# Memory of two- and three-tile cores laid out at its real size, with five and four more landing buffers for weights

## The chip, the cores and the metric

The kernel runs on the 8 cores of one Trainium2 chip. The metric is device time in microseconds, that of the slowest core. The cores share nothing in the program: each computes its own rows of the output and reads all the weights by itself. Three runs of the kernel before gave 848.76, 851.79 and 863.09 us; the median is 851.79.

## What is computed

One step of a decoder layer in float32: an input projection into queries, keys, values, a pooling input and two gates; stick-breaking attention; a pooling branch of trailing means; a gated merge, an output projection and a SwiGLU. It runs on a prompt of 512 tokens and on 8 requests of 4 new tokens each, which also see 2048 cached tokens in 16 pages of 128.

```python
D_MODEL, SEQ, DEC_BATCH, DEC_SEQ, PAST_LEN, PAGE_SIZE = 2048, 512, 8, 4, 2048, 128
N_HEADS, HEAD_DIM, POOL_WIDTH, D_FF = 16, 64, 1024, 5632

def stick_breaking(q, k, v, sb_bias, q_pos, k_pos):
    z = einsum('bthd,bshd->bhts', q, k) * HEAD_DIM ** -0.5 + sb_bias
    causal = k_pos[None, :] < q_pos[:, None]
    log_keep = where(causal, log_sigmoid(-z), 0.0)
    after = cumsum(log_keep, axis=3, reverse=True) - log_keep
    a = exp(where(causal, log_sigmoid(z) + after, -inf))
    return einsum('bhts,bshd->bthd', a, v)

q, k, v, u, g_attn, g_pool = split(rms_norm(x) @ w_in)        # q, k normed per head
a = stick_breaking(q, k, v, ...) @ w_attn_proj                # cached keys ahead, for the requests
h = x + (sigmoid(g_attn) * a + sigmoid(g_pool) * pool_branch(u)) @ w_out
gate, up = split(rms_norm(h) @ w_gate_up)
y = h + (silu(gate) * up) @ w_down
```

## The kernel before

**Roles.** The prompt's tokens are dealt to eight cores (`DEAL`). Seven cores hold 64 rows or so each; they are called few4, few3 and few2 after the number of 128-token tiles whose keys and values they need (4, 3 or 2), and one core ("many") holds the first tokens. A few2 core has two of the requests, few3 and many have one, few4 has none. Core 0 is many; cores 1, 6 and 7 are few3; cores 2 and 4 are few2; cores 3 and 5 are few4. Tile names in the profile begin with few or many.

**Weight stream.** Each core reads all weights in 444 chunks of 128 x 1024 floats (512 KB), in one order that is the same for every role (`STREAM`); a chunk's number in it is called its place, from 0. Places 0 to 87 hold the first two key/value blocks (the keys) among other projections; places 88 to 119 the last two (the values), with the two blocks of the pooling input among the first half of them. Places 112 to 119 are eight value chunks on end. Place 120 on is what follows: gates, pooling, attention projection (`B_ATTN`), output projection (`B_OUT`), SwiGLU, down projection.

**Landing buffers.** SyncE's queue (SP) issues one DMA a chunk, in order of place (`load`, L694), each into a buffer called raw. Before it issues place n it waits on the semaphore `used` until TensorE is done with the chunk that was in that buffer before (`HELD_BY`). The distance back to that chunk is the number of chunks that can be on their way or waiting at once. Which buffers exist is decided in `Role.ring` by a list of spans: for each buffer, the place after whose use its memory is first free, and the last place that it may hold. Many buffers lie under memory that is needed for something else at another time: under cached pages, under key and value memory (`kT`, `v`), under the split inputs `xb_hi` and `xb_lo` (the "x" buffers). The planner gives each place the buffer that came free first. Three of the buffers (the "pool" ones) also wait for the pooled input (L688) and for a store of `u_new`; the first into value memory wait for the store of the new values (`v_stored`). The SP queue is in order, so whatever waits there holds all later chunks.

**Attention.** During the value chunks (places 88 to 119) the cores with requests also do attention. TensorE scores queries against keys (L865 for the prompt, L878 for cached keys), ScalarE and VectorE make weights of the scores, TensorE turns them (L894) and applies them to values (L911, L937); small steps of this stand between the weight products at fixed ticks. GpSimd (POOL) gathers the cached pages by indirect DMA (L1704), a page of 512 KB at a time, 64 of them on a few2 core, two groups of pages ahead for each of keys and values. In the key and value blocks the weights are split into a high and a low part (ScalarE L1016, VectorE L1325), three places ahead of TensorE in the value chunks. The eight L758 products that close a key/value chunk are those of the new tokens.

**Memory.** `kT`, `v` and the x buffers of all few cores are laid out for four tiles (`SPACE` = 512 tokens), although few3 and few2 fill three and two of them. For few2, whose `xb` are already at 264 columns, the cached pages of its second request lie behind them. The attention weights of a few core (`hold`) are written into the second halves of `v` and `kT`.

Of the kernel before, what the change touches and what calls it, by code (L numbers as in the profile page):

```python
# [8 lines left out]
F32 = mybir.dt.float32  # L9
# [7 lines left out]
P = 128  # L17
# [3 lines left out]
NT = 4  # L21
# [122 lines left out]
class Role:  # L144
# [5 lines left out]
    def __init__(s, name, own, seq, requests, halves, every, held, raw, parts, ahead, ahead_v):  # L150
# [13 lines left out]
        s.SPACE = TOKENS if halves else s.SEQ  # L164
        s.X_WIDTH = s.SPACE + NT if requests < 2 else s.TOK
# [57 lines left out]
    def ring(s):  # L223
# [3 lines left out]
        x_read = lambda at: STREAM.index((KV, KV_BLOCKS - 1, min(at // (4 * s.X_WIDTH), KD - 1) // KC))  # L227
        x_free = lambda part, j: x_read(j * X_PLACE + 4 * KC * COL - 1 + (0 if part == 0 or s.X_WIDTH == TOKENS + NT else KD * 4 * s.X_WIDTH))
# [13 lines left out]
        if s.HALVES:  # L242
            spans = {
                "base": base,

                "early": [(-1, K_END if s.REQ else always)] * (IN_PAGES - 1) + [(-1, K_END)] + [(KV_LAST[0], K_END)] * IN_V + [(-1, s.GP_IN_FROM - 1)],
                "parts": [(KV_LAST[-1], always)] * (2 * s.PARTS),

                "x": ([(x_free(0, j), (s.X_OWN_FROM if j < 2 else s.H_FROM) - 1) for j in range(4)]
                      + [(max(x_free(1, j), pages_used[1], samples_turned) if s.REQ > 1 else x_free(1, j), always) for j in range(4)]),  # L250
                "pages": ([(pages_used[0], always)] * 2 + [(pages_used[1], always)] * 2 if s.REQ else []) + [(turned(PROMPT, s.P_UNITS - 1), always)],

                "pool": [(pooled, LAST[B_ATTN] - 1), (pooled, LAST[B_OUT] - 1), (pooled, always)],
                "soft": [(samples_turned, always)],

                "kT": [(values_used[1], min(T_AFTER) - 1), (values_used[1], LAST[B_OUT] - 1)] + [(n, always) for n in keys_used],
                "v": [(values_used[0], always)] * 2 + [(values_used[1], always)] * 2,
                "vs": [(behind(APPLY_NEW), always)],
                "q": [(scored(PROMPT, s.P_UNITS - 1), always), (LAST[B_POOL - 1], always)],
            }  # L260
# [120 lines left out]
class Memory:  # L381


    def __init__(self, nc, s):
# [77 lines left out]
        if not s.HALVES:  # L462
# [15 lines left out]
        (self.kT, self.v, self.kTs, self.vs), (self.x_raw,), after, under_v, more_pair, in_kT = region(  # L478
            (("kT", [P, PAIRS, s.SPACE], F32), ("v", [P, 2, s.SPACE // P, COL], F32), ("kTs", [P, PAIRS, max(s.NS, NT)], F32),
# [13 lines left out]
        if s.HALVES:  # L493
            two_tiles = X_PLACE
            padded = lambda name: [spec for i, here in enumerate(landing(4))
                                   for spec in (here, pad(f"{name}{i}", two_tiles - 4 * KC * COL))]
            rest = 4 * two_tiles - 2 * 4 * D
            x_parts, x_late, (self.x_own, _, self.h, _, self.act_x, _, self.y) = region(
                x_parts, padded("hi") + gates + [pad("gates", rest)] + padded("lo") + merged[:2],
# [3 lines left out]
            if more:  # L503
# [5 lines left out]
                         + in_u[:3] + in_u[4:] + in_kT + late_kv + after_q + after_xq)  # L509
            self.kc, self.vc, self.z_p, self.sum_p = at_pages  # L510
            self.hold = [self.v[:, 1, i, :] for i in range(4)] + [self.kT[:, i, :] for i in range(4)]
# [24 lines left out]
def build(nc, a, o):  # L536
    with ExitStack() as ctx, nc.psum_tensor("ps", [P, 8, COL], F32) as ps:
# [28 lines left out]
        total_zeroed, own_made, total_made, stats_made, var_made, rooted, rstd_made = (  # L566
            sem("total_zeroed"), sem("own_made"), sem("total_made"), sem("stats_made"), sem("var_made"), sem("rooted"),
# [10 lines left out]
        q_zeroed = sem("q_zeroed")  # L578
# [14 lines left out]
        low_kept, joined, gate_scaled, attn_gated, h_made = (  # L593
            sem("low_kept"), sem("joined"), sem("gate_scaled"), sem("attn_gated"), sem("h_made"))
        pool_gated, mixed_made = sem("pool_gated"), sem("mixed_made")
        h_squared, var2_made, rooted2, rstd2_made = (
            sem("h_squared"), sem("var2_made"), sem("rooted2"), sem("rstd2_made"))
# [3 lines left out]
        def programs(s):  # L601
# [73 lines left out]
            def sync(sp):  # L675
                def load(n):
# [3 lines left out]
                    if first and group == "v":  # L680
                        sp.wait_ge(v_stored[index // 2], 16)
# [41 lines left out]
            def tensor(pe):  # L723
# [82 lines left out]
                def sums_of_squares():  # L806

                    pe.wait_ge(const_in, 16)
                    pe.wait_ge(total_made, 1)
# [201 lines left out]
            def scalar(act):  # L1011
# [106 lines left out]
                def place_unit(n):  # L1118
# [9 lines left out]
                    act.wait_ge(q_zeroed, 1 + s.REQ)  # L1128
# [113 lines left out]
                def root2():  # L1242
                    act.wait_ge(var2_made, 1)
                    nc.scalar.activation(mem.root2[0:s.ROWS, :], mem.var2[0:s.ROWS, :], ACT.Sqrt, scale=1.0 / D,
                                         bias=mem.c(C_EPS, s.ROWS)).then_inc(rooted2, 1)
# [76 lines left out]
            def vector(dve):  # L1322
# [234 lines left out]
                def rstd2():  # L1557
                    dve.wait_ge(rooted2, 1)
# [113 lines left out]
            def gpsimd(pool):  # L1672
# [12 lines left out]
                for zeroed in (mem.total, mem.total_s, mem.total_o):  # L1685
                    nc.gpsimd.memset(zeroed[:, :], 0.0).then_inc(total_zeroed, 1)
                pool.wait_ge(total_zeroed, 3)
# [7 lines left out]
                op.then_inc(total_made, 1)  # L1695
                for q in range(s.REQ):
                    nc.gpsimd.memset(mem.qs[q][:, :, :], 0.0).then_inc(q_zeroed, 1)
                nc.gpsimd.memset(mem.qblk[:, :, :], 0.0).then_inc(q_zeroed, 1)
# [205 lines left out]
```

## Time and profile before

| | |
|---|---|
| runs of the kernel before | 848.76, 851.79, 863.09 us |
| profiled execution, its own time | 847.12 us |
| span of its slowest core, core 4 (few2) | 845.3 us, 8164 instructions |
| TensorE busy | 627.7 us, 74% |
| VectorE, ScalarE, GpSimd busy | 25%, 22%, 11% |
| bytes moved by core 4's DMA engines | 272.08 MB, mean 322 GB/s |
| of these by SP's queue / by GpSimd's queue | 237.00 MB / 34.39 MB |

"DMA share" is the mean busy share of the core's 16 DMA engines in a stretch; 1.00 is busy throughout (rounding takes it to 1.03 here and there). A wait is put down to what ended it. A DMA row's time in the chain of waits runs from its issue to its landing. Where a row of the time line merges several instructions, it has the start of the first, the time to the end of the last, and their number.

### The profile page before, as it was taken

The page shows a single profiled execution, that of the slowest core. Times are in us where ns is not written, and L with a number is a line of the kernel's source. Part 1 is how long each engine was busy: PE and PEld are TensorE (multiplying, and loading weights), DVE is VectorE, ACT ScalarE, POOL GpSimd, SP SyncE. Part 2 cuts the span into 40 slices and gives each one's busy share as a digit, 9 for nine tenths or more (in the row PEclk, how much of TensorE's full clock was granted, in tenths as well). Part 3 has the DMA queues.
Part 4 walks back from the last instruction along what each step waited for, and adds up shares of the span by engine and source line. Part 5 has one row for each costly group of instructions (what it writes and reads, how often), then busy time and mean ns, then how long its engine had stood idle before and what let it go on. Part 6 is the DMA issues. An engine that isn't in the chain of part 4 may idle for free.

```text
span 845.3 us, 8164 instructions; the slowest of 8 cores (807.1 to 845.3 us)
## 1 busy us (share of the span) xinstructions
PE 627.7 (74%) x3144; PEld 225.1 (27%) x3144; DVE 208.5 (25%) x373; ACT 186.8 (22%) x360; POOL 97.0 (11%) x117
## 2 busy tenths in 40 slices
PE   1889899878787667964898677676667676766785
PEld 1434344444444334421231111111111111111110
DVE  2521612465566274306120000000000000000000
ACT  2411412455555334240121010100010110000000
POOL 2520000052453443100000000000000000000000
PEclk9899899999898888986899999999999999999998
DMA  4999999869898799899999999999999999999995
GB/s 136 320 336 333 340 358 340 275 237 354 305 337 340 245 337 370 300 312 354 321 334 332 331 339 326 334 334 331 330 335 333 326 346 325 342 328 335 352 412 200
DMA packets 76775, 272.08 MB, mean 322 GB/s; under 512 B 8785, under 2 KB 10961, under 8 KB 76592
## 3 DMA queue, kind: packets, MB, share of 16 engines
q1 hardware_dynamic: 67024, 237.00, 83.0%
q0 software_dynamic: 9696, 34.39, 11.5%
q8 instruction: 29, 0.48, 0.2%
q14 instruction: 26, 0.21, 0.1%
HBM read 270.22 MB, written 1.23 MB: 321 GB/s over the span
## 4 chain that ended last, share of the span: by engine, by line
DMA 60%; PE 21%; DVE 5%; issue 5%; SPq 3%; ACT 3%; POOL 1%; another core or an unknown queue 1%; DVEq 0%; ACTq 0%
DMA few_raw<-weights 53%; PE ps L726 8%; PE ps L793 8%; DMA few_x_own<-x_own 3%; DMA few_psc<-pool_scale 2%; DMA few_vc_b<-cache_v,few_index_v 2%; SPq L694 2%; PE ps L937 1%; PE ps L758 1%; ACT few_w_hi L1016 1%; PE ps L878 1%; DVE few_w_lo L1325 1%; SPq L700 1%; DVE few_sum_s L1484 0%
## 5 line engine op out<-in xcount | busy, mean ns | idle before, releaser
L793 PE MATMUL ps<-few_raw,few_h_x 128*64 128x512 f32 x704 | 188.3, 620 | 76.6 <-DMA few_raw<-weights 76.2
L793 PE MATMUL ps<-few_raw,few_act_x 128*64 128x512 f32 x352 | 94.9, 617 | 34.1 <-DMA few_raw<-weights 33.7
L793 PEld LDWEIGHTS ps<-few_raw,few_h_x 128*64 128x64 f32 x704 | 36.3, 135 | 219.0 <-DMA few_raw<-weights 211.3
L726 PE MATMUL ps<-few_w_hi,few_xb_hi 128*128 128x512 f32 (+1 forms) x146 | 69.5, 476 | 28.1 <-DVE few_w_lo L1325 28.1
L793 PE MATMUL ps<-few_raw,few_xq 128*64 128x512 f32 x320 | 74.8, 605 | 0.4 <-DMA few_raw<-weights 0.4
L1325 DVE TENSOR_TENSOR few_w_lo<-few_raw,few_w_hi 128x1024 fp32r<-128x1024 f32 x41 | 50.3, 1229 | 96.8 <-ACT few_w_hi L1016 96.7
L726 PE MATMUL ps<-few_w_hi,few_xb_lo 128*128 128x512 f32 (+1 forms) x146 | 63.5, 435 | 0.0
L726 PE MATMUL ps<-few_w_lo,few_xb_hi 128*128 128x512 f32 (+1 forms) x146 | 63.1, 432 | 0.0
L1016 ACT CAST few_w_hi<-few_raw 128x1024 fp32r<-128x1024 f32 x41 | 42.7, 1042 | 80.8 <-DMA few_raw<-weights 66.9
L793 PEld LDWEIGHTS ps<-few_raw,few_act_x 128*64 128x64 f32 x352 | 17.4, 134 | 110.8 <-DMA few_raw<-weights 110.8
L726 PEld LDWEIGHTS ps<-few_w_hi,few_xb_hi 128*128 128x128 f32 (+1 forms) x146 | 29.6, 203 | 55.1 <-DVE few_w_lo L1325 35.6
L1390 DVE TENSOR_TENSOR few_silu<-ps,few_silu 64x512 f32<-64x512 f32 x15 | 10.2, 682 | 122.3 <-ACT few_silu L1064 122.3
L1390 DVE TENSOR_TENSOR few_hid<-ps,few_hid 64x512 f32<-64x512 f32 x11 | 7.5, 683 | 127.0 <-ACT few_hid L1064 127.0
L1390 DVE TENSOR_TENSOR few_y<-ps,few_y 64x512 f32<-64x512 f32 x4 | 2.7, 682 | 123.7 <-ACT few_y L1064 123.7
L726 PEld LDWEIGHTS ps<-few_w_lo,few_xb_hi 128*128 128x128 f32 (+1 forms) x146 | 30.2, 207 | 8.5 <-issue 0.4
L793 PEld LDWEIGHTS ps<-few_raw,few_xq 128*64 128x64 f32 x320 | 20.9, 137 | 41.5 <-issue 40.1
L726 PEld LDWEIGHTS ps<-few_w_hi,few_xb_lo 128*128 128x128 f32 (+1 forms) x146 | 30.1, 206 | 5.5 <-issue 0.2
L1064 ACT ACTIVATE few_hid<-ps 64x512 f32<-64x512 f32 x11 | 6.5, 593 | 111.2 <-PE ps L793 111.2
L793 PE MATMUL ps<-few_raw,few_mix_x 128*64 128x512 f32 x128 | 31.1, 639 | 0.0
L1064 ACT ACTIVATE few_y<-ps 64x512 f32<-64x512 f32 x4 | 2.4, 593 | 121.1 <-PE ps L793 121.1
L1064 ACT ACTIVATE few_silu<-ps 64x512 f32<-64x512 f32 x15 | 8.9, 593 | 67.9 <-PE ps L793 67.9
L1704 POOL DMA_INDIRECT few_kc<-cache_k,few_index_k x16 | 17.4, 1090 | 41.2 <-PE ps L878 38.5
(181 smaller groups left out, 562.1 us busy)
## 6 DMA issues: line engine op xcount, KB each, us to landing
few_raw<-weights SPq DMA_DIRECT2D x444, 512.0 KB, 18.4
few_x_raw<-xT SPq DMA_DIRECT2D x8, 264.0 KB, 12.5
few_psc<-pool_scale SPq DMA_DIRECT2D x1, 512.0 KB, 20.0
few_x_own<-x_own SPq DMA_DIRECT2D x1, 512.0 KB, 23.2
y<-few_y SPq DMA_DIRECT2D x4, 128.0 KB, 11.6
few_const<-const SPq DMA_DIRECT2D x1, 340.5 KB, 11.1
few_kc<-cache_k,few_index_k POOLq DMA_INDIRECT x16
few_kc_b<-cache_k,few_index_k POOLq DMA_INDIRECT x16
```

The lines of the kernel that those rows point to most:

```text
L694: sp.dma_start(raw(n)[:, :, :].rearrange("p k c -> p (k c)"), a["weights"][n]).then_inc(loaded[s.SLOT[n]], 16)
L700: sp.dma_start(mem.x_raw[:, KC * i:KC * i + KC, :], a["xT"][:, KC * i:KC * i + KC, 0:s.TOK]).then_inc(x_in[i], 16)
L726: mm = nc.tensor.matmul(out, x, w[:, k, :], start=start and i == 0, stop=stop and i == 2)
L758: mm = nc.tensor.matmul(ps[at:at + s.NS, S_KV, KV_COLS], mem.xq[:, KC * j + k, 0:s.NS], raw(n)[:, k, cols], start=j == 0, stop=last)
L793: mm = nc.tensor.matmul(bank(i)[k * s.ROWS:(k + 1) * s.ROWS, :], operand(i)[:, at, 0:s.ROWS], raw(n)[:, k, :], start=j == 0, stop=kt >= BL ...
L878: mm = nc.tensor.matmul(z[at:at + 32, :], mem.qs[s.request_of(u)][:, p, :], keys, start=p < 4, stop=p >= 4)
L937: mm = nc.tensor.matmul(S[at:at + 32, :], mem.samples[part % s.REQ][2][:, b * P + at:b * P + at + 32], values[:, :, j * P:(j + 1) * P], st ...
L1016: nc.scalar.copy(hi(n)[:, :, :], raw(n)[:, :, :]).then_inc(hi_made, 1)
L1064: nc.scalar.activation(to, bank(i)[rows, :], ACT.Copy, scale=scale).then_inc(*((low_kept, 1) if s.HALVES else (bank_free[BANK_OF[i]], 1)))
L1325: nc.vector.tensor_tensor(lo(n)[:, :, :], raw(n)[:, :, :], hi(n)[:, :, :].bitcast(F32), ALU.subtract).then_inc(lo_made, 1)
L1390: op = nc.vector.tensor_tensor(to, src, to, ALU.add)
L1704: pool.indirect_dma_start(pages_of(part, of_keys)[:, places(part).start + j, :], None, a[cache], bass.IndirectOffsetOnAxis(index[:, i:i + ...
```

## The change

For roles with two requests (few2, `COMPACT`) the key and value memory shrinks to two tiles; the space that comes free takes the attention weights (`hold`, until now in the empty halves) and two landing buffers that are free from the start to the end. For all few roles `xb` is as wide as the tokens it holds (few3: 388 columns, was 516; few4: 512, was 516; few2 stays at 264), and the room behind it, up to the 16 tiles' size that is set aside, is filled with landing buffers (`SPARE`): 3 for few2, 4 for few3, none for few4. These are free from the start until `psc` is loaded there, so they take places up to 119 or 118. In all few2 has 50 buffers instead of 47, few3 52 instead of 48: few2's key and value memory, which gave eight late buffers, now gives six (two each in `kT`, `v` and `hold`). Some semaphores are merged; nothing waits for more or less by that. The instructions of the engines are the same ones in the same order; the buffers of the SP queue's loads differ, and with them what each load waits for.

```diff
-        s.SPACE = TOKENS if halves else s.SEQ
-        s.X_WIDTH = s.SPACE + NT if requests < 2 else s.TOK
+        s.COMPACT = requests > 1
+        s.SPACE = TOKENS if halves and not s.COMPACT else s.SEQ
+        s.X_WIDTH = -(-s.TOK // 4) * 4
+        s.X_END = 2 * KD * 4 * s.X_WIDTH + 4 * s.COMPACT * (2 * held * GP * AW + 3 * GP * PAGE)
+        s.SPARE = (16 * X_PLACE - s.X_END) // (4 * KC * COL) if halves else 0
...
-                "kT": [(values_used[1], min(T_AFTER) - 1), (values_used[1], LAST[B_OUT] - 1)] + [(n, always) for n in keys_used],
-                "v": [(values_used[0], always)] * 2 + [(values_used[1], always)] * 2,
+                "kT": ([(keys_used[1], min(T_AFTER) - 1), (keys_used[1], LAST[B_OUT] - 1)] if s.COMPACT else
+                       [(values_used[1], min(T_AFTER) - 1), (values_used[1], LAST[B_OUT] - 1)] + [(n, always) for n in keys_used]),
+                "v": [(values_used[half], always) for half in range(2) for _ in range(2 - s.COMPACT)],
+                "hold": [(n, always) for n in values_used] + [(-1, always)] * 2 if s.COMPACT else [],
...
+                "spare": [(-1, s.PSC_FROM - 1)] * s.SPARE,
...
-                        sp.wait_ge(v_stored[index // 2], 16)
+                        sp.wait_ge(v_stored[index // (2 - s.COMPACT)], 16)
...
-            self.hold = [self.v[:, 1, i, :] for i in range(4)] + [self.kT[:, i, :] for i in range(4)]
+            self.hold = ([under_vs[0][:, i, :] for i in range(PAIRS)] if s.COMPACT else
+                         [self.v[:, 1, i, :] for i in range(4)] + [self.kT[:, i, :] for i in range(4)])
```

What the planner makes of it on the SP queue of a few2 core, at two places. A name such as few2_raw0 is a landing buffer; the number behind it only names the allocation. First, places 92 to 98, at the start of the value chunks; before:

```order
L694 DMA few2_raw0_325<-weights 128x1024 [waits used]
L694 DMA few2_raw1_326<-weights 128x1024 [waits used]
L694 DMA few2_raw2_327<-weights 128x1024 [waits used]
L694 DMA few2_raw3_328<-weights 128x1024 [waits used]
L694 DMA few2_raw4_329<-weights 128x1024 [waits used]
L694 DMA few2_raw0_325<-weights 128x1024 [waits used]
L694 DMA few2_raw1_326<-weights 128x1024 [waits used]
```

and of the change, places 92 to 102:

```order
L707 DMA few2_raw36_435<-weights 128x1024 [waits used]
L707 DMA few2_raw37_436<-weights 128x1024 [waits used]
L707 DMA few2_raw39_456<-weights 128x1024 [waits used]
L707 DMA few2_raw40_457<-weights 128x1024 [waits used]
L707 DMA few2_raw41_458<-weights 128x1024 [waits used]
L707 DMA few2_raw0_331<-weights 128x1024 [waits used]
L707 DMA few2_raw1_332<-weights 128x1024 [waits used]
L707 DMA few2_raw2_333<-weights 128x1024 [waits used]
L707 DMA few2_raw3_334<-weights 128x1024 [waits used]
L707 DMA few2_raw4_335<-weights 128x1024 [waits used]
L707 DMA few2_raw36_435<-weights 128x1024 [waits used]
```

A cycle of five buffers (raw0 to raw4) has become one of ten: raw36 and raw37 are the two beside `hold`, raw39 to raw41 the three behind `xb`. Place n waited for the use of place n-5, and now for that of n-10.

Second, places 118 to 128, where the value chunks end; before:

```order
L694 DMA few2_raw32_423<-weights 128x1024 [waits used]
L694 DMA few2_raw34_425<-weights 128x1024 [waits used,v_stored0]
L694 DMA few2_raw35_426<-weights 128x1024 [waits used,v_stored0]
L694 DMA few2_raw1_326<-weights 128x1024 [waits used]
L694 DMA few2_raw39_447<-weights 128x1024 [waits used]
L694 DMA few2_raw26_411<-weights 128x1024 [waits used,pool_step,u_stored]
L694 DMA few2_raw27_412<-weights 128x1024 [waits used,pool_step,u_stored]
L694 DMA few2_raw28_413<-weights 128x1024 [waits used,pool_step,u_stored]
L694 DMA few2_raw2_327<-weights 128x1024 [waits used]
L694 DMA few2_raw3_328<-weights 128x1024 [waits used]
L694 DMA few2_raw40_449<-weights 128x1024 [waits used]
```

and of the change:

```order
L707 DMA few2_raw1_332<-weights 128x1024 [waits used]
L707 DMA few2_raw2_333<-weights 128x1024 [waits used]
L707 DMA few2_raw3_334<-weights 128x1024 [waits used]
L707 DMA few2_raw4_335<-weights 128x1024 [waits used]
L707 DMA few2_raw32_431<-weights 128x1024 [waits used,v_stored0]
L707 DMA few2_raw34_433<-weights 128x1024 [waits used]
L707 DMA few2_raw36_435<-weights 128x1024 [waits used]
L707 DMA few2_raw42_459<-weights 128x1024 [waits used]
L707 DMA few2_raw26_417<-weights 128x1024 [waits used,pool_step,u_stored]
L707 DMA few2_raw27_418<-weights 128x1024 [waits used,pool_step,u_stored]
L707 DMA few2_raw28_419<-weights 128x1024 [waits used,pool_step,u_stored]
```

Before, the late buffers (raw32 in `kT`, raw34 and raw35 in `v`, raw39 in `xb`, raw26 to raw28 where the pooling input lies) come in from place 118 on, beside raw0 to raw4. Now the cycle of ten runs on to place 121 without raw36, raw37 and raw39 to raw41 being due, then one buffer in `v`, one in `hold` and one in `xb` come in; the three that wait for the pooled input moved from places 123 to 125 to places 126 to 128. Worked out from the planner's list of spans, the highest place that may be issued once TensorE is done with a value chunk is:

| done with place | 111 | 112 | 113 | 114 | 115 | 116 | 117 | 118 | 119 |
|---|---|---|---|---|---|---|---|---|---|
| before, may issue to | 116 | 120 | 125 | 126 | 128 | 131 | 136 | 138 | 150 |
| change, may issue to | 121 | 124 | 129 | 129 | 130 | 133 | 138 | 140 | 152 |

For few3 the same two rows, from "done with 111" to "done with 119", are 117, 123, 129, 132, 135, 138, 142, 144, 150 before and 121, 125, 129, 130, 132, 134, 140, 143, 151 with the change. `psc` (512 KB, L708) goes into the queue after place 151 on few2, and after place 153 with the change.

## Rows read from the trace of the kernel before

**Rows 1.** Spans of the cores and their mean granted TensorE clock
```profile
core 0: 826.8 us, clock 0.960
...
core 2: 842.7 us, clock 0.954
...
core 4: 845.3 us, clock 0.946
core 5: 809.9 us, clock 0.983
...
core 7: 832.8 us, clock 0.976
```

**Rows 2.** Core 4's chain that ended last, shares of the span by engine
```profile
DMA 60%; PE 21%; DVE 5%; issue 5%; SPq 3%; ACT 3%; POOL 1%; another core or an unknown queue 1%; DVEq 0%; ACTq 0%
```

**Rows 3.** Core 4 by stretch: busy us of engines, PE clock, DMA share, GB/s
```profile
20.00:160.00 140.00, 127.61 (x611) 60.80 (x610) 42.94 (x65) 39.28 (x66) 18.74 (x34) 0.94 1.00 339
160.00:360.00 200.00, 155.85 (x1184) 86.37 (x1182) 109.61 (x225) 94.43 (x204) 74.37 (x73) 0.91 0.87 308
360.00:800.00 440.00, 310.92 (x1236) 70.70 (x1232) 49.53 (x74) 46.70 (x81) 0.00 (x0) 0.97 1.01 333
800.00:820.00 20.00, 16.84 (x64) 3.17 (x64) 1.36 (x2) 0.59 (x1) 0.00 (x0) 1.00 1.03 411
```

**Rows 4.** Core 4 where its DMA engines idle, same columns
```profile
160.00:180.00 20.00, 16.12 (x84) 8.78 (x81) 17.19 (x25) 13.34 (x27) 4.21 (x5) 1.00 0.54 175
...
335.00:340.00 5.00, 3.93 (x27) 2.46 (x26) 1.50 (x6) 1.82 (x5) 0.74 (x1) 0.77 0.85 280
340.00:345.00 5.00, 5.00 (x39) 3.03 (x41) 2.15 (x4) 2.00 (x4) 1.14 (x2) 1.00 0.69 249
```

**Rows 5.** Core 4's time line, SP queue: start us, us to the last, chunks issued
```profile
287.02 2.66 SPq L694 DMA_DIRECT2D few_raw<-weights  x4
...
296.95 0.81 SPq L694 DMA_DIRECT2D few_raw<-weights  x2
...
306.67 4.56 SPq L694 DMA_DIRECT2D few_raw<-weights  x4
...
321.06 1.50 SPq L694 DMA_DIRECT2D few_raw<-weights  x2
...
326.96 1.47 SPq L694 DMA_DIRECT2D few_raw<-weights  x3
...
341.17 4.92 SPq L694 DMA_DIRECT2D few_raw<-weights  x7
```

**Rows 6.** Core 4's time line, TensorE, end of value chunks 112 and 119
```profile
286.34 0.62 PE L758 MATMUL ps<-few_raw,few_xq 128*8 128x256 f32 x8
...
350.24 0.62 PE L758 MATMUL ps<-few_raw,few_xq 128*8 128x256 f32 x8
```

**Rows 7.** Core 4's time line, GpSimd, the first gather
```profile
178.65 1.97 POOL L1704 DMA_INDIRECT few_kc<-cache_k,few_index_k  x1 [0.30 <-issue]
```

**Rows 8.** Core 4, who waited for all its gathers (L1704): us, times
```profile
  PE ps L878: 3.0, 1
  PE ps L937: 1.1, 1
```

**Rows 9.** Core 4's cached-key scores, one request's: ns min/median/max, first and last start
```profile
L878 PE MATMUL ps<-few_kc,few_qs x128: 376/379/636, 193.9 to 324.4; 128*32 128x256 f32 x128
```

**Rows 10.** Core 4's chain of waits in order of time: start us, us, what
```profile
321.79 15.97 DMA few_vc_b<-cache_v,few_index_v
...
362.10 20.05 DMA few_psc<-pool_scale
```

**Rows 11.** Core 5 (few4) by stretch, columns as in rows 3
```profile
160.00:180.00 20.00, 20.00 (x88) 11.23 (x87) 1.91 (x2) 3.02 (x4) 0.00 (x0) 1.00 0.64 234
...
800.00:805.00 5.00, 1.51 (x7) 0.20 (x4) 1.37 (x2) 0.59 (x1) 0.00 (x0) 1.00 0.09 25
```

**Rows 12.** Core 4, what ended ScalarE's idle time before L1016, 160 to 345 us
```profile
  DMA few_raw<-weights: 6.3, 6
```

More of the change, by code:

```diff
@@ L225, in ring, with x_free @@
         always = PLACES
-        x_read = lambda at: STREAM.index((KV, KV_BLOCKS - 1, min(at // (4 * s.X_WIDTH), KD - 1) // KC))
-        x_free = lambda part, j: x_read(j * X_PLACE + 4 * KC * COL - 1 + (0 if part == 0 or s.X_WIDTH == TOKENS + NT else KD * 4 * s.X_WIDTH))
+        def x_free(at):
+            tiles = [kt for half in range(2) for kt in range(KD)
+                     if at < (half * KD + kt + 1) * 4 * s.X_WIDTH and (half * KD + kt) * 4 * s.X_WIDTH < at + 4 * KC * COL]
+            return STREAM.index((KV, KV_BLOCKS - 1, max(tiles, default=0) // KC))
         behind = lambda tick: PLACE_OF[tick] + (not s.within(tick))
@@ L247, in ring @@
                 "parts": [(KV_LAST[-1], always)] * (2 * s.PARTS),
-                "x": ([(x_free(0, j), (s.X_OWN_FROM if j < 2 else s.H_FROM) - 1) for j in range(4)]
-                      + [(max(x_free(1, j), pages_used[1], samples_turned) if s.REQ > 1 else x_free(1, j), always) for j in range(4)]),
+                "x": ([(x_free(j * X_PLACE), (s.X_OWN_FROM if j < 2 else s.H_FROM) - 1) for j in range(4)]
+                      + [(max(x_free((8 + j) * X_PLACE), pages_used[1], samples_turned) if s.COMPACT else x_free((8 + j) * X_PLACE),
+                          always) for j in range(4)]),
                 "pages": ([(pages_used[0], always)] * 2 + [(pages_used[1], always)] * 2 if s.REQ else []) + [(turned(PROMPT, s.P_UNITS - 1), always)],
@@ L477, in __init__ @@
         in_kT = landing(2) if s.HALVES else [pad("sample", 148192 - 148064)] + landing(4)
-        (self.kT, self.v, self.kTs, self.vs), (self.x_raw,), after, under_v, more_pair, in_kT = region(
-            (("kT", [P, PAIRS, s.SPACE], F32), ("v", [P, 2, s.SPACE // P, COL], F32), ("kTs", [P, PAIRS, max(s.NS, NT)], F32),
+        under_vs = [("hold", [P, PAIRS, s.SEQ], F32), pad("hold", 2 * 4 * KC * COL)] if s.COMPACT else []
+        (self.kT, self.v, *under_vs, self.kTs, self.vs), (self.x_raw,), after, under_v, more_pair, in_kT = region(
+            (("kT", [P, PAIRS, s.SPACE], F32), ("v", [P, 2, s.SPACE // P, COL], F32), *under_vs, ("kTs", [P, PAIRS, max(s.NS, NT)], F32),
              ("vs", [S_TILE + max(s.NS, NT), AW], F32)),
@@ L494, in __init__ @@
             two_tiles = X_PLACE
+            spare = landing(s.SPARE)
             padded = lambda name: [spec for i, here in enumerate(landing(4))
@@ L592, in build @@
         psc_in, x_own_in = sem("psc_in"), sem("x_own_in")
-        low_kept, joined, gate_scaled, attn_gated, h_made = (
-            sem("low_kept"), sem("joined"), sem("gate_scaled"), sem("attn_gated"), sem("h_made"))
+        low_kept, gate_scaled, attn_gated, h_made = (
+            sem("low_kept"), sem("gate_scaled"), sem("attn_gated"), sem("h_made"))
         pool_gated, mixed_made = sem("pool_gated"), sem("mixed_made")
-        h_squared, var2_made, rooted2, rstd2_made = (
-            sem("h_squared"), sem("var2_made"), sem("rooted2"), sem("rstd2_made"))
+        h_squared, var2_made, rstd2_made = (
+            sem("h_squared"), sem("var2_made"), sem("rstd2_made"))
         silu_made, hidden_made, y_made = sem("silu_made"), sem("hidden_made"), sem("y_made")
```

30 lines of the change are left out of this document (15 added, 15 removed).

## The prediction

> **What bounds the kernel now.** I read the spans of the cores first [rows 1]. The two few2 cores end last, core 4 at 845.3 us and core 2 at 842.7; the next is core 7 (few3) at 832.8, then core 0 (many) at 826.8. So the metric is made by few2, and nothing that a few3 core gains counts, until few2 has come down by 12.5 us.
>
> The chain that ended last on core 4 is DMA for 60% and TensorE for 21% [rows 2]. The stretches say which DMA, and when [rows 3]. From 20 to 160 us the 16 DMA engines are busy throughout (share 1.00, 339 GB/s). From 160 to 360 us, the value chunks with attention, the share is 0.87: 200 x 0.13 = 26 us of idle DMA. From 360 to 800 us it is 1.01 again, at 333 GB/s. In that last stretch TensorE is busy for 311 of 440 us, that is, it waits for weights. So a few2 core takes as long as its bytes need, plus the time that its DMA engines stand idle between 160 and 360 us, plus a short start and tail. More buffers can only pay by taking idle DMA time out of that stretch, and only what is still ahead when the last idle time there is over counts.
>
> The idle has two main parts here [rows 4]. Between 160 and 180 us the share is 0.54, which is 9.2 us idle: the ring shrinks from 14 places back to 5 as the pages take their memory, and SP has to wait until TensorE has used what was read ahead. The last is between 335 and 345 us: 0.75 + 1.55 = 2.3 us. In between there are smaller ones, each while SP waits for a chunk to be used. TensorE itself doesn't lack weights there: in 185 us ScalarE's split waits 6.3 us for them in all, six times [rows 12], and it runs three places ahead. Attention's own chain sets that pace.
>
> **The change part by part.** *A chunk's price.* 524,288 B at 339 GB/s is 1.55 us, at 333 GB/s 1.57 us. After 800 us core 4 moves 411 GB/s [rows 3], since from about 801 us core 5 moves almost nothing (share 0.09, 25 GB/s [rows 11]). A chunk that has been read before then shortens what is left at the end, so it is worth 1.28 us, and not 1.57.
>
> *Places 0 to 87.* The ring grows from 11 or 15 places to 16 or 20. The DMA engines are already busy throughout [rows 3], so this gives nothing; what covers it is that queue of chunks under way.
>
> *Start of the value chunks.* Place 92 now waits for place 82 and not for 87 (the first excerpt of the order). Five chunks more are issued into the hole at 160 to 180 us. They need 5 x 1.55 = 7.7 us of the 9.2 us that are idle, so they fit. Core 5 has share 0.64 in the same stretch [rows 11], so it doesn't compete for much. From here on core 4 is five chunks ahead.
>
> *In the value chunks* both rings step by one place for each place that TensorE uses. Each load leaves at the same event as before, five places further on. The DMA traffic, its idle time and its contention with the gathers stay as they are, and the lead stays five.
>
> *End of the value chunks.* Here the lead shrinks. SP's bursts in the time line [rows 5] are the steps of the ring before: 4 chunks at 287.0 us, 2 at 297.0, 4 from 306.7 to 311 (three after the pooled input, one after chunk 114), 2 at 321.1, 3 at 327.0, and 5 at 341.2 with 2 more at 345.1. They reach places 120, 122, 126, 128, 131, 136 and 138, which is what the planner's list gives. The end of chunk 112 stands at 286.34 + 0.62 us, and chunk 119 ends at 350.9 us [rows 6]. By the same list the change reaches 124, 125, 129, 130, 133, 138 and 140. So the lead goes from five to 4, 3, 3, 2, 2, 2 and 2: before, `kT` and `v` brought buffers late which now are in use from the start or gone, and `hold` takes their place only in part. DMA runs out at the last limit that binds, place 131 at 335 to 341 us before, place 133 with the change. From 341 us on the share is 1.0 up to the end. The lead that counts is two chunks, worth 2 x 1.28 = 2.6 us.
>
> *Gathers.* TensorE waits for a gather only twice, 3.0 and 1.1 us [rows 8], both late: a gather issued at 321.79 us needs 15.97 us to land [rows 10], among weight chunks. From 306.7 to 327 us the change issues 4 + 0 + 1 + 3 = 8 chunks where 9 are issued now, 1.5 us of traffic less. The end of the value chunks comes earlier by something between 0 and 4.1 us; I take 1.0 us, near the low end, since it is one chunk fewer. It counts fully, as the DMA engines then wait for that end.
>
> *Later.* For places 165 to 180 the ring is one place shorter (30 instead of 31). TensorE stands still there for `psc`, 20.05 us from its issue at 362.10 us [rows 10]. `psc` goes in two places later and the queue is two chunks ahead, so it lands at the same time. I cost it at nothing; what covers it is some four to seven chunks still queued when TensorE goes on at about 392 us. Without that cover it would cost up to the two chunks gained.
>
> *Few3 cores* get four chunks ahead early. By their list they fall to 4 behind before after place 116 (134 against 138). At worst that is 4 x 1.57 = 6.3 us, 839.1 us for core 7, still less than few2.
>
> **Sum.** 845.3 - 2.6 - 1.0 = 841.7 us of span. The profiled execution took 847.1 us, 1.8 us more than its span, so 843.5 us. The median of the runs is 4.7 us over that execution; on that scale the forecast is 851.8 - 3.6 = 848.2 us.
>
> **The rivals.**
>
> *The lead of five stays.* If something else than the ring held SP back at 321 to 341 us, or the last idle hole were filled, five chunks count: 6.4 us, with the 1.0 us 844.4. For it speaks the large hole at 160 us. Against it, the bursts fall exactly on the steps of the list.
>
> *Nothing is left.* If the shorter ring after place 164 lets DMA run dry while TensorE waits for `psc`, the two chunks are given back: 851.8 us. For it: the ring is full at that point. Against: the queue holds four chunks or more, 6 us, when TensorE starts again.
>
> *Slower, through the gathers.* The five extra chunks are in the queue just before the first gathers. The first is issued at 178.65 us [rows 7] and needed at 193.9 us [rows 9], 15.2 us later. If it took the 15.97 us of the late one, and the second page of the pair, issued some 2.2 us behind it, as long, the scores would start 2.9 us late and all of the value chunks with them. If the late waits doubled too, that is 4.1 us more. The sum is 7.0 - 2.6 = 4.4 us slower, 856.2 us. It decides once waits for gathers grow by more than 2.6 us. Against it: the five chunks need 7.7 us from 160 us on and should be through by about 178 us, when the gathers start; after that the traffic is that of before.
>
> The Trainium skill bears on this one, in DMA: Bandwidth & Descriptors, section Queues, rings and completion order: each DMA engine takes packets in turn from the rows that have work. By that rule a gather would get half of the engines however many weights are queued, so the first pair would need about 4 x 1.55 = 6.2 us, the scores would start on time, and the sum would lose nothing. The row of 15.97 us is longer than that rule alone would make it, with up to eight gathers issued in one string before it, so I keep the rival.
>
> The HBM Reference of the Trainium skill, section Specifications (TRN2), gives each of two cores that share a stack about 358 GB/s. Priced with that alone, a chunk is worth an estimated 1.46 us and two are 2.9 us; the row of 411 GB/s after core 5 has ended gives 2.6.
>
> *Another core decides.* Core 7 would have to lose 9 us; its worst is 6.3.
>
> **Numbers.** The forecast's mechanism (two chunks and up to a few us from the gathers; 846.5 to 850 us) gets 0.5, the lead of five 0.15, nothing left 0.15, slower 0.15, another core or something unseen 0.05. The rivals reach from 844.4 to 856.2 us; the runs of before spread from 848.8 to 863.1, so I widen the low side to 841 and keep 857 as the high. The measurement tells about 2% from no change, 17 us; no case here reaches that. Faster by over 2% 0.03, slower by over 2% 0.03, within 0.94.
>
> **What would show it.** In core 4's profile of the change: the DMA share at 160 to 180 us rises from 0.54 to 0.9 or so; the SP bursts at the last value chunks are of 3, 1, 4, 1, 3 and 5 chunks; there is more idle DMA before 341 us, some 5 us from 320 on instead of 2.3; the bytes landed at 360 us are two chunks more. The first scores of cached keys still start near 194 us. Wrong would be: a first score after 197 us, an idle hole between 372 and 400 us, a lead other than two chunks at 360 us, or the value chunks ending at another time than 347 to 351 us.

## The result and the profile after

The change took 840.04 us in the median of four runs (838.9 to 855.47), the kernel before 850.88 us beside it; the ratio is 0.987, interval 0.985 to 0.989. That is 10.8 us less, where 3.6 us less was forecast, and below the range of 841 to 857. A later repetition gave a ratio of 0.989 (0.985 to 0.993). Ratios leave disturbed runs out, which medians don't. Gains below are one minus the ratio, times 851 us.

The profiled execution took 840.1 us. The spans of its cores, to be held against [rows 1]:

```profile
core 2: 832.4 us, clock 0.962
...
core 4: 838.3 us, clock 0.952
...
core 7: 835.0 us, clock 0.972
```

Core 4 came down by 7.0 us, core 2 by 10.3, and core 7 (few3) is now only 3.3 us behind core 4. The rows by stretch of core 4, with the columns of [rows 3] and [rows 4]:

```profile
20.00:160.00 140.00, 125.19 (x598) 59.11 (x598) 43.63 (x67) 38.15 (x64) 19.35 (x35) 0.95 1.00 336
160.00:360.00 200.00, 161.24 (x1204) 89.40 (x1203) 109.70 (x225) 95.76 (x206) 72.62 (x73) 0.91 0.92 323
360.00:800.00 440.00, 314.29 (x1251) 71.48 (x1252) 49.54 (x74) 46.34 (x81) 0.00 (x0) 0.97 1.00 333
...
160.00:180.00 20.00, 16.10 (x87) 8.46 (x87) 15.69 (x24) 13.22 (x28) 1.04 (x2) 1.00 0.88 319
335.00:340.00 5.00, 4.52 (x36) 2.90 (x36) 1.24 (x2) 2.00 (x4) 0.50 (x1) 1.00 0.98 328
340.00:345.00 5.00, 2.35 (x25) 1.32 (x18) 0.43 (x1) 0.69 (x1) 0.58 (x1) 1.00 1.01 326
```

The same stretch on core 2, first before, then after:

```profile
160.00:360.00 200.00, 159.19 (x1188) 88.26 (x1184) 109.72 (x225) 94.67 (x205) 73.55 (x73) 0.89 0.89 311
```

```profile
160.00:360.00 200.00, 165.49 (x1248) 89.80 (x1246) 111.05 (x227) 104.13 (x218) 74.10 (x73) 0.93 0.94 336
```

The account still holds that time is bytes plus idle DMA. From 160 to 360 us the idle time is 200 x (1 - share): on core 4 it went from 26 to 16 us, on core 2 from 22 to 12. Ten microseconds of idle DMA are gone on either core, and before and behind this stretch the share is 1.00 or 1.01. On core 4 only 7.0 of them show in the span: in its first 160 us this execution moved 307 GB/s where the one before moved 312, which is 0.8 MB or some 2.4 us less. The hole at 160 to 180 us is filled (0.54 to 0.88, 6.8 us), and the one at 335 to 345 us is gone too (0.98 and 1.01; 2.3 us).

SP's late bursts on core 4 (time line; start us, us to the last, chunks), against [rows 5]:

```profile
288.09 1.28 SPq L707 DMA_DIRECT2D few_raw<-weights  x3
...
297.96 0.33 SPq L707 DMA_DIRECT2D few_raw<-weights  x1
...
304.25 2.48 SPq L707 DMA_DIRECT2D few_raw<-weights  x4
...
321.83 0.33 SPq L707 DMA_DIRECT2D few_raw<-weights  x1
...
326.46 1.47 SPq L707 DMA_DIRECT2D few_raw<-weights  x3
...
335.22 4.99 SPq L707 DMA_DIRECT2D few_raw<-weights  x7
```

They are of 3, 1, 4, 1, 3 and 5 + 2 chunks, as forecast from the planner's list. But the last one, which TensorE's use of place 117 sets off, begins at 335.2 us and not at 341.2, while the end of place 119 stands where it stood, at 349.7 us:

```profile
349.08 0.62 PE L771 MATMUL ps<-few_raw,few_xq 128*8 128x256 f32 x8
```

On core 2 the last value chunk ends much earlier, 338.4 us instead of 350.1. First before, then after:

```profile
349.44 0.62 PE L758 MATMUL ps<-few_raw,few_xq 128*8 128x256 f32 x8
```

```profile
337.75 0.62 PE L771 MATMUL ps<-few_raw,few_xq 128*8 128x256 f32 x8
```

So there is a gain that is no lead at all: the value chunks themselves take less time. From the last products of place 91 to those of place 119 core 4 took 166.6 us instead of 170.2, core 2 155.4 instead of 168.0.

The forecast named the lead at 360 us as a sign. Core 4 from the start to 360 us, first before, then after:

```profile
0.00:360.00 360.00, 285.23 (x1794) 148.64 (x1796) 156.22 (x295) 138.87 (x277) 97.04 (x117) 0.92 0.90 310
```

```profile
0.00:360.00 360.00, 286.85 (x1801) 148.94 (x1801) 155.93 (x295) 139.05 (x278) 95.62 (x117) 0.93 0.92 316
```

6 GB/s more over 360 us is 2.2 MB, some four chunks and not two. On core 2 the same rows have 311 and 324 GB/s, some nine chunks.

**Where the value chunks got faster.** Core 2 of the kernel before at the start of the value chunks: ScalarE, then VectorE, then TensorE (start us, us, engine, line, then in brackets the idle time before it and what ended it).

```profile
183.72 1.05 ACT L1016 CAST few_w_hi<-few_raw 128x1024 fp32r<-128x1024 f32 x1 [0.46 <-PE ps L726]
184.80 1.28 ACT L1299 ACT_TABLE_LOAD   x1
190.39 1.04 ACT L1016 CAST few_w_hi_v<-few_raw 128x1024 fp32r<-128x1024 f32 x1 [4.31 <-DMA few_raw<-weights]
...
191.47 1.23 DVE L1325 TENSOR_TENSOR few_w_lo_v<-few_raw,few_w_hi_v 128x1024 fp32r<-128x1024 f32 x1 [5.43 <-ACT few_w_hi_v L1016]
192.73 0.23 DVE L1463 SCALAR_TENSOR_TENSOR few_z_s<-ps,few_par,few_const 128x8 f32<-128x8 f32 x1
...
193.01 0.41 PE L878 MATMUL ps<-few_kTs,few_qs 128*32 128x8 f32 x16 [6.18 <-DVE few_z_s L1463]
```

ScalarE waits 4.31 us for the weights of place 97, which it splits three places ahead. VectorE's half of the split waits behind it, and behind that in VectorE's queue stands L1463, a 0.23 us step of attention. Its scores had been there since about 185 us, and TensorE's next scores wait for it: 6.18 us. The same place with the change:

```profile
186.97 1.05 ACT L1029 CAST few_w_hi_v<-few_raw 128x1024 fp32r<-128x1024 f32 x1
...
188.05 1.25 DVE L1338 TENSOR_TENSOR few_w_lo_v<-few_raw,few_w_hi_v 128x1024 fp32r<-128x1024 f32 x1 [1.13 <-ACT few_w_hi_v L1029]
189.33 0.23 DVE L1476 SCALAR_TENSOR_TENSOR few_z_s<-ps,few_par,few_const 128x8 f32<-128x8 f32 x1
...
189.61 0.31 PE L891 MATMUL ps<-few_kTs,few_qs 128*32 128x8 f32 x16 [1.90 <-DVE few_z_s L1476]
```

ScalarE doesn't wait for the chunk, and TensorE waits 1.90 us. That much is left because the split's own work still stands ahead of L1476 (L1463 before). What ended ScalarE's idle time before the split from 160 to 345 us on core 2, before:

```profile
  PE ps L758: 7.1, 4
  PE ps L726: 6.0, 6
  DMA few_raw<-weights: 5.7, 4
```

and after, where the line on DMA has gone:

```profile
  PE ps L739: 5.1, 6
  PE ps L771: 4.4, 3
```

Why place 97 was late is in SP's time line of core 2 before:

```profile
182.15 1.84 SPq L694 DMA_DIRECT2D few_raw<-weights  x2
```

In the ring of five it can be issued only when place 92 is used, 183.7 us (182.15 + 1.84 - 0.33), and it lands 6.7 us later among the eight first gathers. With the ring of ten it is asked for once place 87 is used, five places earlier. On core 4 of the same kernel no wait of ScalarE for weights was longer than 2.0 us, and its places 91 to 94 took 9.9 us beside core 2's 14.7; the loss there is spread over several shorter waits.

### The profile page after: what moved, and what is told of

The parts are those of the page before. It is cut to its first block, busy times and chain, and to the rows that moved or that the text cites. A ratio compares the mean times of both kernels' runs of the same rounds, so it can differ in the third digit from the quotient of the medians.

```text
span 838.3 us, 8162 instructions; the slowest of 8 cores (806.8 to 838.3 us)
## 1 busy us (share of the span) xinstructions
PE 626.8 (75%) x3144; PEld 225.0 (27%) x3144; DVE 208.2 (25%) x373; ACT 186.6 (22%) x360; POOL 95.6 (11%) x117
## 4 chain that ended last, share of the span: by engine, by line
DMA 58%; PE 26%; DVE 5%; issue 4%; SPq 3%; ACT 3%; another core or an unknown queue 1%; POOL 0%; ACTq 0%; DVEq 0%
DMA few_raw<-weights 53%; PE ps L806 9%; PE ps L739 9%; DMA few_psc<-pool_scale 2%; PE ps L950 2%; PE ps L891 2%; DMA few_kc<-cache_k,few_index_k 1%; SPq L707 1%; PE ps L771 1%; DMA few_vc_b<-cache_v,few_index_v 1%; ACT few_w_hi L1029 1%; DVE few_w_lo L1338 1%; SPq L713 1%; PE ps L907 1%; PE ps L878 1%
## 5 line engine op out<-in xcount | busy, mean ns | idle before, releaser
L806 PE MATMUL ps<-few_raw,few_mix_x 128*64 128x512 f32 x128 | 28.6, 596 | 0.0
```

Of the source, the lines that this page charges most:

```text
L806: mm = nc.tensor.matmul(bank(i)[k * s.ROWS:(k + 1) * s.ROWS, :], operand(i)[:, at, 0:s.ROWS], raw(n)[:, k, :], start=j == 0, stop=kt >= BL ...
```

## The experiments

Theories: **A**, only the lead at the end counts (the forecast). **C**, a late weight chunk blocks attention's steps in the in-order queues. **W**, TensorE lacks the weights themselves. **D**, other cores' traffic matters. The letters in the earlier expectations differ: in few2_only A stands for few2's own gain, by whatever way, and B for D; in early_only, late_only and before_ahead2 D stands for A; E, in two of them, is that late gathers make the gain. The table has the time from the start of place 91's last products (L758 or L771) to those of place 100, cores 4 and 2, in one execution each, and ScalarE's waits for weights from 160 to 352 us on the two cores together.

| kernel | ratio (interval) | 91 to 100, us | waits, us |
|---|---|---|---|
| before | 1 | 37.3, 38.6 | 12.0 |
| change | 0.987 (0.985 to 0.989) | 34.4, 32.1 | 0 |
| few2_only | 0.986 (0.982 to 0.990) | 31.9, 35.6 | 0 |
| early_only | 0.994 (0.992 to 0.997) | 31.8, 35.7 | 0.5 |
| late_only | 0.998 (0.994 to 1.001) | 38.9, 40.1 | 9.1 |
| two_extra | 0.989 (0.986 to 0.993) | 33.5, 34.5 | 1.0 |
| before_ahead2 | 0.999 (0.996 to 1.002) | 38.0, 41.1 | 12.5 |
| before_split_last | 0.996 (0.993 to 0.999) | 34.7, 32.0 | 11.5 |
| before_late_v | 1.000 (0.998 to 1.003) | 38.2, 39.1 | 7.0 (without one of 10.4 that ends before the value chunks) |
| few3_only | 1.000 (0.998 to 1.003) | 38.6, 40.0 | 11.8 |

**Which cores.** few2_only leaves few3 and few4 as before:

```diff
-        s.X_WIDTH = -(-s.TOK // 4) * 4
+        s.X_WIDTH = s.TOK if s.COMPACT or not halves else TOKENS + NT
```

> Only the two-tile cores get the new memory; three- and four-tile cores are as before. Theory A (the gain is made on the two-tile cores, cores 2 and 4): 838 to 842 us, as the whole change. Rival B (part of it comes from the other cores asking for their bytes at other times, through the memory that pairs of cores share): 844 to 850 us, cores 2 and 4 longer than with the whole change by 3 us or more.

It took 840.13 us: the whole gain. The other half, few3_only, sets `COMPACT` to False and gives `SPARE` buffers to roles with one request or none:

> The change for the few3 and few4 cores alone; few2 has the buffers of before. By the theory that cores 2 and 4 alone set the time, and by C: 851, as before, cores 2 and 4 at 842 to 852 us. Rival D (the few3 cores' traffic matters to the few2 cores): a part of the gain, 845 to 848 us.

It gained nothing (852.38 us beside 851.21), and by its interval at most 2.1 us. The gain is few2's own, and D has nothing to explain.

**Early or late.** early_only closes the five buffers behind place 102:

```diff
-                "hold": [(n, always) for n in values_used] + [(-1, always)] * 2 if s.COMPACT else [],
+                "hold": [(n, always) for n in values_used] + [(-1, 102)] * 2 if s.COMPACT else [],
...
-                "spare": [(-1, s.PSC_FROM - 1)] * s.SPARE,
+                "spare": [(-1, 102 if s.COMPACT else s.PSC_FROM - 1)] * s.SPARE,
```

> The two-tile cores' five extra landing buffers take places up to 102 only; from place 103 on the ring steps by five again. Theory C (weights that land late hold up ScalarE's and VectorE's queues, in order, ahead of the attention chain at the start of the value chunks): the start of the value chunks stays shorter, by about 5 us on core 2 where the profile of the change has it 5.7 us shorter by place 95, and the end of the value chunks comes at least 4 us before that of the kernel before on core 2; 845 to 848 us. Rival D (only the lead in chunks counts, the pace of the value chunks is attention's own): no lead is left after place 103, so 850 to 853 us, as before. Rival E (late gathers make it): as before at the start, 850 us.

late_only opens them only behind place 102 (`(102, always)` and `102` as the first place in the same two lines).

> The mirror image: the two-tile cores' five extra buffers are there from place 103 on, not before. Theory C (late weights at the start of the value chunks hold up the queues): the 5.7 us on core 2 at place 95 are not there, the rest of the gain is; 843 to 848 us. Rival D (lead alone): two chunks, 2.6 us, 848 us. Rival E (gathers and weights get out of each other's way late in the value chunks): all of the gain, 839 to 842 us.

By the planner's list early_only may issue at the end of the value chunks exactly what the kernel before may (131, 136 and 138), so it keeps no lead. It still gained 4.9 us, and the row by which it did stands in the time line of its core 2:

```profile
183.51 0.62 PE L771 MATMUL ps<-few_raw,few_xq 128*8 128x256 f32 x8
192.60 0.62 PE L771 MATMUL ps<-few_raw,few_xq 128*8 128x256 f32 x8
```

From place 91 to 94 that is 9.1 us; the kernel before took 14.7 there:

```profile
181.47 0.62 PE L758 MATMUL ps<-few_raw,few_xq 128*8 128x256 f32 x8
196.20 1.04 PE L758 MATMUL ps<-few_raw,few_xq 128*8 128x256 f32 x8
```

late_only has the full lead of the change at the end (133, 138 and 140) but not the early chunks. It gained 2.0 us, uncertain by 2.8 either way. That agrees with the 2.6 us that the forecast worked out for the lead alone, and also with nothing; it isn't the whole gain, which E had asked for.

**Is it the queue?** before_split_last gives the kernel before no buffer. On few2 it moves the splits behind the attention steps of their place, in places 94 to 97, on ScalarE and in the same way on VectorE:

```diff
-                        if m in s.SPLIT_IN[n]:
+                        if m in s.SPLIT_IN[n] and not (s.REQ > 1 and n in range(94, 98)):
                             split_hi(m)
...
                     steps(END[n])
+                    for m in s.PREPARED_IN[n]:
+                        if m in s.SPLIT_IN[n] and s.REQ > 1 and n in range(94, 98):
+                            split_hi(m)
```

> The kernel before, in which the few2 cores do the weight splits of places 97 to 100 (ScalarE L1016, VectorE L1325) behind the attention steps of places 94 to 97 instead of ahead of them; buffers, loads and gathers are as before. Theory C (a late weight chunk blocks attention, because the split that waits for it stands ahead of attention's steps in the in-order queues of ScalarE and VectorE): the score step L1463 no longer stands behind the 4.3 us wait at 190 us, TensorE's wait of 6.2 us at L878 on core 2 falls to about 2, places 91 to 94 take 9 to 10 us instead of 14 to 15, and the kernel takes about 846.5 us (4 to 5 less). Rival W (TensorE lacks the weights themselves): the chunk lands as late as before, TensorE waits for the split instead of the score, and the time is that of before, 851. Rival A (only the lead in chunks counts, the pace of the value chunks is attention's own): 851 too.

It gained 3.7 us (interval 1.1 to 6.2). VectorE and TensorE of its core 2, at the place of the rows above:

```profile
187.30 0.23 DVE L1466 SCALAR_TENSOR_TENSOR few_z_s<-ps,few_par,few_const 128x8 f32<-128x8 f32 x1
...
190.90 1.25 DVE L1328 TENSOR_TENSOR few_w_lo_v<-few_raw,few_w_hi_v 128x1024 fp32r<-128x1024 f32 x1 [1.59 <-ACT few_w_hi_v L1016]
```

```profile
187.99 0.31 PE L878 MATMUL ps<-few_kTs,few_qs 128*32 128x8 f32 x16
...
189.83 0.62 PE L758 MATMUL ps<-few_raw,few_xq 128*8 128x256 f32 x8
```

The attention step runs at 187.30 us, ahead of the split, and the scores don't wait. Places 91 to 94 take 7.1 us. Its ScalarE still waits 4.9 us for weights in four waits (the two few2 cores 11.5 us, as good as before), but places 91 to 100 take 34.7 and 32.0 us, as with the change. That is C as against W: what cost time was who stood behind the wait. How much of the 3.7 us is the wait for weights, and how much the split's own work that no longer stands ahead, comes up again below. The Trainium skill, PSUM — Partial Sum Buffer, section Engine vs sequencer instructions, says that ScalarE's and VectorE's queues are strictly first in, first out; these rows agree.

**Other ways to cure the wait.** before_ahead2 splits two places ahead instead of three on few2, so each split asks for its weights a place later; its last argument of the few roles is `3 - (tiles == 2)` for `3`.

> The kernel before with one number changed: on the two-tile cores a value chunk is split two places ahead of its use and not three, so ScalarE turns to it later and finds it landed. No buffer is added. Theory C (the gain is ScalarE and VectorE no longer waiting in order for weights): 843 to 848 us, no wait of ScalarE for weights over 2 us between 165 and 345 us. Rival D (lead in chunks): 850 to 853 us, nothing gained. If the split is now too late for TensorE, 852 to 860 us with waits of L726 for the low parts.

It changed nothing, a miss for the number that I had put to C. But the wait that C blames wasn't cured: ScalarE still waited 6.2 and 6.3 us on cores 4 and 2, up to 3.6 and 3.2 us at once, and behind that TensorE waited 5.4 and 7.0 us for the same step L1463. before_late_v holds back the four first gathers of values:

```diff
+                if s.REQ > 1:
+                    pool.wait_ge(used, 95)
                 for part in range(AHEAD):
                     gather("cache_v", mem.index_v, False, part, v_page)
```

> The kernel before, in which GpSimd of the few2 cores issues the first four gathers of cached values only after TensorE is done with place 94 (190 us or later instead of 184 to 186 us); they are first needed at 213 us. Nothing else is changed. Theory C: the weights of places 96 and 97 no longer share the DMA engines with these gathers, ScalarE's waits for weights near 190 us (4.3 us on core 2) are gone or under 1 us, places 91 to 94 take 9 to 10 us, and the kernel takes 846 to 848 us. Rival A: 851, as before. If the postponed gathers then arrive too late for the keys' next ones, the value stage would get 1 to 3 us back and the time would be 849 or so.

Again a miss for the number that I had put to C. On core 2 the load of place 97 was shorter, 3.5 us from its issue instead of 6.7 (183.2 to 186.7 us), so the gathers do slow it; but it is issued when it was, ScalarE still asks first and waits 2.50 us, and places 91 to 94 still take 12.9 us.

```profile
186.71 1.04 ACT L1016 CAST few_w_hi_v<-few_raw 128x1024 fp32r<-128x1024 f32 x1 [2.50 <-DMA few_raw<-weights]
```

So the ring of five is what makes the chunk late, and the gathers only add to it. The Trainium skill, DMA: Bandwidth & Descriptors, section Queues, rings and completion order, says that each DMA engine takes packets in turn from the queue rows that have work for it; 6.7 us beside the value gathers and 3.5 without them agree in sign.

**How many buffers.** two_extra drops the three behind `xb` on few2 (`SPARE` only where `not s.COMPACT`):

> The change with two of few2's five early buffers (those beside hold) and none behind xb; few3 as in the change. By the planner's list the ring at the start of the value chunks is a cycle of seven places (before five, change ten), and at the end of the value chunks it reaches 133, 138 and 140 as in the change. Theory C with a threshold: two chunks more at 180 us are enough to have place 97 landed when the split asks for it near 187 us, so ScalarE's waits for weights from 160 to 352 us fall from 6 us to under 2 and the gain is most of the whole: 842 to 844 us. Theory A (the lead at the end of the value chunks alone): 848.5 us. If the gain goes with the number of chunks read early (1.57 us each), two of them and the late part give 851.1 - 3.1 - 2.6 = 845.4 us.

842.60 us, 9.0 us less than before: the two early buffers bring most of the gain, as in C with a threshold. The waits for weights from 180 us on are gone on both cores, though the hole at 160 to 180 us is filled only to 0.64 and 0.67. The three others are worth some 2 us, less than the intervals can tell.

**On top of the change.** after_again is the change itself, as a measure (844.06 us beside 852.01).

> The change itself again, as the measure for the kernels beside it: 840 to 841 us, the first gather at 180 to 183 us, places 91 to 94 in about 9 us, no wait of ScalarE for weights from 160 to 352 us on core 2 or 4.

It had 0.4 us of waits for weights on core 4 and none on core 2. after_split_last adds the edit above to it.

> The change, and the few2 cores do the splits of places 97 to 100 behind the attention steps of places 94 to 97, as in the like edit on the kernel before, which gained 3.7 us there. Theory C: the weights land in time here, so the split no longer holds anything back for a wait on DMA, and the edit is worth only what the split's own work ahead of attention's steps costs (two to three microseconds at most; core 2 took 7.1 us for places 91 to 94 with it on the kernel before, 9.1 with the change): 838 to 841 us, and less gain than on the kernel before. If the 3.7 us came from something else than the late chunk, it should be gained again in full on top of the change: 836.5 us.

841.51 us, ratio 0.986 (0.982 to 0.990), against 0.989 (0.985 to 0.993) for after_again: not told apart, and by point value the step gains 2.7 us here where it gained 3.7 on the kernel before, so these times alone don't say which part of the 3.7 us was the late chunk. The rows do for one place: from place 91 to 94 core 2 takes 14.7 us before and 7.1 with before_split_last; with the chunk in time it takes 9.1, and 7.1 with this step. So of the 7.6 us there 2.0 are the split's own work and 5.6 the late chunk. On its core 2 a new wait took what the step had given: TensorE came to the first cached keys before they had landed.

```profile
PE ps L891 <- DMA few_kc<-cache_k,few_index_k: 7.3, 2, 7.0
```

after_split_all does the splits last in all of places 91 to 118:

> The change, and the few2 cores do the splits behind the attention steps in all of places 91 to 118. Each place with attention steps may come up to 1 us earlier: 835 to 841 us for cores 2 and 4, with core 7 at 835. If the split, now later, is itself waited for by TensorE (L739, L771), it is slower than the change by a few us. The time is then 841 to 845.

851.68 us: it gave the whole gain back. TensorE, core 2, waits from 160 to 352 us (total, times, longest):

```profile
PE ps L739 <- DVE few_w_lo L1341: 20.0, 7, 6.5
```

Where weights land in time, a split behind the attention steps is late for TensorE itself. after_split_both does the same on few3 too.

> As the run with the splits behind the attention steps in places 91 to 118, but on the few3 cores too, which stand 3 us behind the few2 cores with the change. 833 to 840 us if the edit helps; the same as that run if the few2 cores still end last.

It took 855.91 us, and its few3 cores rose to 844 to 854 us. No kernel here is shown to be faster than the change.

## Why the prediction was wrong

- **What bounds the kernel** held: cores 2 and 4 decide, time is bytes plus idle DMA, nothing was gained in places 0 to 87 (share 1.00 both times).
- **Five chunks into the hole** held: 0.54 to 0.88, 6.8 us of the 7.7 forecast.
- **"TensorE itself doesn't lack weights ... Attention's own chain sets that pace"** is the step that failed. ScalarE's 6.3 us of waits [rows 12] were read as slack because ScalarE runs three places ahead of TensorE. That is true of the split weights and not of what stands behind the split in the same queue. On core 2, which the prediction did not look at there, one wait of 4.3 us became 6.2 us of TensorE, where 1.9 us are left with the change. This term, set at nothing, is 4.9 us (2.6 to 7.1) by early_only. By before_split_last, which touches nothing but the order, it is 3.7 us (1.1 to 6.2), with a part that is the split's own work. Each load left at the same event as forecast, but the events themselves came earlier, and the forecast had counted nothing for that.
- **The end's bursts** were forecast to the chunk. The lead's price of 2.6 us stands beside 2.0 in late_only, too uncertain to confirm it.
- **Two chunks of lead** was the wrong way to price the end in the whole change: at 360 us it was some four on core 4. There the gather waits moved. Before, TensorE waited 2.96 us for a page of keys just ahead of place 117, while SP had nothing it might issue:

```profile
331.61 1.93 PE L878 MATMUL ps<-few_kc_b,few_qs 128*32 128x256 f32 x16 [2.96 <-DMA few_kc_b<-cache_k,few_index_k]
```

After, it waited behind place 118, with seven more chunks allowed and the DMA engines busy:

```profile
344.91 1.88 PE L950 MATMUL ps<-few_vc_b,few_wT_s 128*32 128x256 f32 x16 [2.65 <-DMA few_vc_b<-cache_v,few_index_v]
```

  The wait is about as long, and the DMA engines don't stand idle behind it. So the idle time before 345 us, which the forecast let grow from 2.3 to 5 us, went. This is read from one execution each; no run isolates it.
- **Gathers, 1.0 us less** is not what the rows show: TensorE's waits for gathers on core 4 went from 4.1 us in two to 5.4 us in three. No run isolates this term.
- **First scores near 194 us** missed: core 4 had them at 197.2 us, past the 197 us that was named as a sign of being wrong. Its first gather was issued at 182.3 us instead of 178.7. Some 2.5 us of that is a later start of the value chunks, which moves between executions of any of these kernels (place 82's last products from 158.5 to 166.3 us on core 4), so this was not a usable sign. But a piece of the rival through the gathers is in it, a wait that the execution before did not have:

```profile
PE ps L891 <- DMA few_kc<-cache_k,few_index_k: 2.2, 1, 2.2
```

- **Rivals.** The kernel did not get slower through the first gathers. "The lead of five stays" was nearer in size (844.4 us), and one of its two conditions came true: the last idle hole was filled. That was not the five chunks staying ahead, since the planner's list leaves two, but the use of place 117 coming 6 us earlier.

What stays open: early_only and late_only add up to 6.9 us, the whole is 9.4 to 10.8 us. The intervals leave room for that to be chance (some 3.6 us on the sum); that a head start and a longer ring help each other was not isolated. And of the 12.6 us by which core 2's value chunks got shorter, 6.6 us lie between places 91 and 100, where the account above holds; the other 6.0 us come later, and their cause stays open.

## What to carry to other kernels

A wait is not slack because its engine runs ahead: look at what else stands behind it in that engine's in-order queue, and at who waits for that. When buffers are added, ask which loads they take out of a busy time and into an idle one, and price both the lead and each wait that disappears. By point value two buffers at the right time did nearly all that five did, and putting every consumer of a late transfer last in its queue costs more than it saves.

## What the runs showed of the hardware

In all fourteen profiled executions exactly one of cores 2 and 4 had a stop of 4.4 to 6.1 us in ScalarE near 280 us, ahead of the copy of the prompt's result, released by something that the profile puts on another core. Before, it was core 4; its row, and behind it that of core 2 in the same execution:

```profile
282.35 0.34 ACT L1195 COPY few_oT<-ps 128x224 f32<-128x224 f32 x1 [5.59 <-remote]
```

```profile
280.17 0.34 ACT L1195 COPY few_oT<-ps 128x224 f32<-128x224 f32 x1 [1.21 <-PE ps L911]
```

TensorE waits 4.7 us for it on one core and 0.5 on the other; places 109 to 112 take 27 us instead of 21, and the granted clock then falls to 0.5 (the 1.2 GHz level) for some microseconds after a stretch in which TensorE did nothing:

```profile
278.00:282.00 4.00, 0.15 (x5) 0.01 (x1) 0.00 (x0) 0.00 (x0) 2.25 (x3) 0.66 1.10 328
282.00:286.00 4.00, 3.17 (x8) 2.50 (x8) 1.86 (x5) 0.34 (x1) 0.00 (x0) 0.50 0.69 273
```

In twelve of the fourteen the core with the stop was the last to end (not in after_split_all and after_split_both). It is there with and without the change. What it is was not tried.
